# The end of the first mixer reordered, sample decays on another engine, and projections that begin with the tokens' high part

### What does this kernel compute?

```python
def mixer_even(h, conv0, ssm0, w_in, ...):              # layer 0
    u, v, z, xbc, dt = jnp.split(h @ w_in, SPLIT0, axis=-1)
    u = jax.nn.gelu(u)
    v = layernorm(jax.nn.gelu(v), a_ln_g, a_ln_b)       # v rows of the samples are an output (av_sample)
    ya = chunk_spatial_gate(u, v, a_ws, a_bs)           # u * (tril(W_s[h]) @ v + b_s[h]), 8 heads, chunks of 128
    ...
    y, ssm_new = ssd_scan(...)                          # the samples: s = exp(dt*a) * s + dt*x*B, y = C s
    yb = group_rmsnorm(y * jax.nn.silu(z), b_norm, 2)   # two groups of 512 columns
    out = jnp.concatenate([ya, yb], axis=-1) @ w_out

x = x + rmsnorm(m, norm_mix_post); h = rmsnorm(x, norm_x_pre)
x = x + rmsnorm(cross_attend(h, mem_k, mem_v, wq, wo))  # then swiglu (layer 0) or top-2-of-8 experts (layer 1)
```

### What does the change do?

The sample's v rows get a buffer of their own, and their copy no longer waits for the stores of `kv_tile`. The second head group's squares and their sums move ahead of those rows and of the spatial-gate heads. Each of these heads gets one bias product over both chunks, 256 columns, in place of two of 128. The decay of the samples' states moves from GpSimd (one operation per sample) to ScalarE (eight per sample). GpSimd waits for the last head before the first attention's caches are loaded, for all stores of the memory projections, and for the last `xo0` product before the next mixer's states are loaded. At the first quarter columns (`c0 == 0`) of the projections in `PARTS`, TensorE does a pair of chunks at a time: both products with the tokens' high part for all tiles, as each high part is there, then those with the low part.

```diff
-        av_o = at(SC + 6336, D, NB)
+        av_o = at(SC + 16580, D, NB)
...
-            pool.wait_ge(S("exc_ready"), 1)
             for b in range(NB + 1):
-                if b < NB:
-                    pool.wait_ge(S(f"state_loaded{b % 4}"), 16 * (b // 4 + 1))
-                    g.tensor_tensor(s0[b % 4], s0[b % 4], exc[:, :, b:b + 1].broadcast_to([P, DC, P]), ALU.mult) \
-                        .then_inc(S("s0_decayed"), 1)
...
             pool.wait_ge(S("gate_done"), 1)
+            pool.wait_ge(tile_done, done(n_of("mixA", 7)))
...
-                pool.wait_ge(S("kv_stored"), 64 * (l + 1))
+                pool.wait_ge(S("kv_stored"), 128)
...
                     pool.wait_ge(S("v_cache_used"), NB)
+                    pool.wait_ge(tile_done, done(n_of("xo0", 7)))
                     for b in range(NB):
                         g.dma_start(s_raw[b], a["state_hgrn"][0, b].rearrange("h k v -> k h v")) \
...
-                        for i in range(nt):
-                            b = take(n + i) if k0 == 0 else bank(n + i)
-                            for k in range(2):
-                                c = k0 + k
-                                if ready is not None and c0 == 0 and i == 0:
-                                    ready(c)
-                                part = slice(k * width + i * P, k * width + (i + 1) * P)
-                                mm(b[:, 0:T], hi[:, part], hi_x(c), start=(c == 0), stop=False)
-                                mm(b[:, 0:T], hi[:, part], lo_x(c), start=False, stop=False)
-                                last = mm(b[:, 0:T], lo[:, part], hi_x(c), start=False, stop=(c == chunks - 1))
...
+                        if c0 == 0 and name in PARTS:
+                            for c in (k0, k0 + 1):
+                                pe.wait_ge(S("x_hi_made"), PARTS[name] + c + 1)
+                                for i in range(nt):
+                                    b = take(n + i) if c == 0 else bank(n + i)
+                                    part = slice((c - k0) * width + i * P, (c - k0) * width + (i + 1) * P)
+                                    mm(b[:, 0:T], hi[:, part], hi_x(c), start=(c == 0), stop=False)
+                                    mm(b[:, 0:T], lo[:, part], hi_x(c), start=False, stop=False)
+                            for c in (k0, k0 + 1):
+                                pe.wait_ge(S("x_lo_made"), PARTS[name] + c + 1)
+                                for i in range(nt):
+                                    part = slice((c - k0) * width + i * P, (c - k0) * width + (i + 1) * P)
+                                    last = mm(bank(n + i)[:, 0:T], hi[:, part], lo_x(c), start=False, stop=(c == chunks - 1))
+                                    if c == chunks - 1:
+                                        last.then_inc(tile_done, 1)
...
             project_kv(7, 0), project_kv(7, 1)
+            for g in range(2):
+                for c in range(4):
+                    pe.wait_ge(S("yz_squares"), 4 * g + c + 1)
+                    last = mm(ps[:, 4 + 2 * g, 0:T], ones, HT[:, 4 * g + c, :], start=(c == 0), stop=(c == 3))
+            last.then_inc(S("gate_done"), 1)
...
                 b = take(n_of("mixA", h))
+                mm(split(b[:, 0:TP], 2), ones[32:33, :], bsr[:, h * P:(h + 1) * P].unsqueeze(1).broadcast_to([1, 2, P]),
+                   start=True, stop=False, skip_group_check=True)
                 for j in range(2):
-                    mm(b[:, j * P:(j + 1) * P], v_tm[:, j, h * P:(h + 1) * P], wsT[:, h, :], start=True, stop=False)
-                    last = mm(b[:, j * P:(j + 1) * P], ones[32:33, :], bsr[:, h * P:(h + 1) * P], start=False, stop=True)
+                    last = mm(b[:, j * P:(j + 1) * P], v_tm[:, j, h * P:(h + 1) * P], wsT[:, h, :], start=False, stop=(j == 1),
+                              skip_group_check=True)
                 last.then_inc(tile_done, 1)
-            for g in range(2):
-                for c in range(4):
-                    pe.wait_ge(S("yz_squares"), 4 * g + c + 1)
-                    last = mm(ps[:, 4 + 2 * g, 0:T], ones, HT[:, 4 * g + c, :], start=(c == 0), stop=(c == 3))
-            last.then_inc(S("gate_done"), 1)
...
+            def decay(b_):
+
+                act.wait_ge(S(f"state_loaded{b_ % 4}"), 16 * (b_ // 4 + 1))
+                for c in range(DC):
+                    last = f(s0[b_ % 4][:, c, :], s0[b_ % 4][:, c, :], ACT.Copy, scale=exc[:, c, b_:b_ + 1])
+                last.then_inc(S("s0_decayed"), 1)
+
+            act.wait_ge(S("exc_ready"), 1)
+            decay(0), decay(1)
...
                 f(U[:, c, :], b[:, 0:T], ACT.Gelu_apprx_tanh).then_inc(empty["a"], 1)
+                if c == 3:
+                    decay(2), decay(3), decay(4)
+                if c == 5:
+                    decay(5)
...
             kv_out(4)
+            decay(6)
             kv_out(5)
+            decay(7)
...
-            kv_out(7)
-            act.wait_ge(S("kv_stored"), 128)
-            copies("avT", [av_o[:, i * 512:(i + 1) * 512] for i in range(2)], lambda b: b[0:NB, :])
             act.wait_ge(S("yz_ready"), 1)
             for c in range(DC):
                 f(HT[:, c, :], Z[:, c, :], ACT.Square).then_inc(S("yz_squares"), 1)
+            kv_out(7)
+            copies("avT", [av_o[:, i * 512:(i + 1) * 512] for i in range(2)], lambda b: b[0:NB, :])
             first_hi("out0")
```

More of the change, by code:

```diff
@@ L818, in _, with project_split @@
             at_quarter = [0]
-            def project_split(name, cols, hi_x, lo_x, ready=None, chunks=DC, sums=None, beside=None):
+            def project_split(name, cols, hi_x, lo_x, chunks=DC, sums=None, beside=None):
                 n = n_of(name)
@@ L832, in project_split @@
                         _, hi, lo = quarter_of(q)
-                        for i in range(nt):
-                            b = take(n + i) if k0 == 0 else bank(n + i)
-                            for k in range(2):
-                                c = k0 + k
-                                if ready is not None and c0 == 0 and i == 0:
-                                    ready(c)
-                                part = slice(k * width + i * P, k * width + (i + 1) * P)
-                                mm(b[:, 0:T], hi[:, part], hi_x(c), start=(c == 0), stop=False)
-                                mm(b[:, 0:T], hi[:, part], lo_x(c), start=False, stop=False)
-                                last = mm(b[:, 0:T], lo[:, part], hi_x(c), start=False, stop=(c == chunks - 1))
-                            if k0 + 2 == chunks:
-                                last.then_inc(tile_done, 1)
-                            elif i == nt - 1:
-                                last.then_inc(part_used, 1)
+                        if c0 == 0 and name in PARTS:
[13 more added lines that the diff above has]
+                                        last.then_inc(tile_done, 1)
+                            if k0 + 2 < chunks:
+                                last.then_inc(part_used, 1)
+                        else:
+                            for i in range(nt):
+                                b = take(n + i) if k0 == 0 else bank(n + i)
+                                for k in range(2):
+                                    c = k0 + k
+                                    part = slice(k * width + i * P, k * width + (i + 1) * P)
+                                    mm(b[:, 0:T], hi[:, part], hi_x(c), start=(c == 0), stop=False)
+                                    mm(b[:, 0:T], hi[:, part], lo_x(c), start=False, stop=False)
+                                    last = mm(b[:, 0:T], lo[:, part], hi_x(c), start=False, stop=(c == chunks - 1))
+                                if k0 + 2 == chunks:
+                                    last.then_inc(tile_done, 1)
+                                elif i == nt - 1:
+                                    last.then_inc(part_used, 1)
@@ L859, in token_lo @@
                 return x_lo[:, c, :]
[L861 to L866, removed]
             def project_kv(g, half):
@@ L1096, in _ @@
                 b = take(n_of("mixA", h))
+                mm(split(b[:, 0:TP], 2), ones[32:33, :], bsr[:, h * P:(h + 1) * P].unsqueeze(1).broadcast_to([1, 2, P]),
+                   start=True, stop=False, skip_group_check=True)
                 for j in range(2):
-                    mm(b[:, j * P:(j + 1) * P], v_tm[:, j, h * P:(h + 1) * P], wsT[:, h, :], start=True, stop=False)
-                    last = mm(b[:, j * P:(j + 1) * P], ones[32:33, :], bsr[:, h * P:(h + 1) * P], start=False, stop=True)
+                    last = mm(b[:, j * P:(j + 1) * P], v_tm[:, j, h * P:(h + 1) * P], wsT[:, h, :], start=False, stop=(j == 1),
+                              skip_group_check=True)
                 last.then_inc(tile_done, 1)
-            for g in range(2):
-                for c in range(4):
-                    pe.wait_ge(S("yz_squares"), 4 * g + c + 1)
```

(14 more changed lines are left out.)

### What did one profiled run look like?

One profiled execution on the slowest core, in us unless ns is written; L12 is line 12 of the kernel. 1 busy time (PEld: TensorE's weight loads), 2 busy tenths in 40 slices (PEclk: granted clock), 3 DMA queues, 4 the chain that ended last, 5 costly groups with the idle time before them and its releaser, 6 DMA issues.

```text
span 2150.2 us, 30071 instructions
## 1 busy us (share of the span) xinstructions
PE 1998.5 (93%) x10789; PEld 1640.9 (76%) x10789; DVE 1497.0 (70%) x2172; ACT 1216.3 (57%) x1609; POOL 143.3 (7%) x171
## 2 busy tenths in 40 slices
PE   7989998898899988978877999999999999999996
PEld 5774646775799988967466888888888888888875
DVE  2404654564566457555545999999999999999997
ACT  3331122432544455444235888888888887888875
POOL 2000211002000000211100000000000000000110
PEclk9999997997999999979787999999999999999998
DMA  5323674656454534676617999999999999999992
GB/s 146 135 101 127 205 223 137 231 169 223 144 190 157 196 125 142 217 229 251 231 40 288 383 352 396 371 383 374 376 374 372 381 369 391 365 384 374 375 384 112
DMA packets 236095, 560.25 MB, mean 261 GB/s; under 512 B 10662, under 2 KB 13954, under 8 KB 236006
## 3 DMA queue, kind: packets, MB, share of 16 engines
q1 hardware_dynamic: 213422, 474.87, 61.7%
q0 software_dynamic: 22592, 84.26, 11.6%
HBM read 529.57 MB, written 29.62 MB: 260 GB/s over the span
## 4 chain that ended last, share of the span: by engine, by line
PE 82%; DVE 8%; DMA 5%; ACT 2%; issue 2%; POOL 1%; DVEq 0%; ACTq 0%; POOLq 0%
PE banks L1392 9%; PE banks L1394 9%; PE banks L1393 9%; PE banks L840 6%; PE banks L841 6%; PE banks L842 6%; PE banks L808 6%; PE banks L874 5%; PE banks L1385 5%; PE banks L1383 5%; PE banks L1384 5%; PE banks L894 2%; DMA arena<-in_state_hgrn 1%; PE banks L1402 1%; DVE arena L2085 1%
## 5 line engine op out<-in xcount | busy, mean ns | idle before, releaser
L2418 DVE TENSOR_TENSOR weight_parts<-arena,weight_parts 128x1024 fp32r<-128x1024 f32 x672 | 805.7, 1232 | 63.4 <-ACT weight_parts L1748 32.6
L1748 ACT ACTIVATE weight_parts<-arena 128x1024 fp32r<-128x1024 f32 x672 | 700.9, 1061 | 145.9 <-PE banks L1394 92.1
L1392 PE MATMUL banks<-weight_parts,token_parts 128*128 128x512 f32 x896 | 356.2, 398 | 7.9 <-DVE weight_parts L2418 7.9
L1394 PE MATMUL banks<-weight_parts,token_parts 128*128 128x512 f32 x896 | 350.2, 391 | 0.0
L1393 PE MATMUL banks<-weight_parts,token_parts 128*128 128x512 f32 x896 | 349.5, 390 | 0.0
L840 PE MATMUL banks<-token_parts,weight_parts 128*128 128x264 f32 x992 | 296.6, 299 | 41.6 <-DVE token_parts L1843 22.7
L1441 ACT ACTIVATE weight_parts<-arena 128x1024 fp32r<-128x1024 f32 (+1 forms) x158 | 161.0, 1034 | 240.4 <-PE banks L842 128.7
L841 PE MATMUL banks<-token_parts,weight_parts 128*128 128x264 f32 x992 | 290.7, 293 | 0.0
L842 PE MATMUL banks<-token_parts,weight_parts 128*128 128x264 f32 x992 | 290.3, 293 | 0.0
L1799 DVE TENSOR_TENSOR weight_parts<-arena,weight_parts 128x1024 fp32r<-128x1024 f32 (+1 forms) x158 | 184.9, 1196 | 131.9 <-ACT weight_parts L1441 131.5
L840 PEld LDWEIGHTS banks<-token_parts,weight_parts 128*128 128x128 f32 x992 | 195.9, 197 | 48.5 <-issue 28.7
(11 more groups left out here) (451 smaller groups left out, 2390.6 us busy)
## 6 DMA issues: line engine op xcount, KB each, us to landing
arena<-in_moe_w_gate SPq DMA_DIRECT2D x112, 1024.0 KB, 7.6
arena<-in_moe_w_up SPq DMA_DIRECT2D x112, 1024.0 KB, 8.0
arena<-in_moe_w_down SPq DMA_DIRECT2D x112, 1024.0 KB, 7.4
arena<-in_ev_w_in SPq DMA_DIRECT2D x18, 1024.0 KB, 4.8
arena<-in_cache_mem_k POOLq DMA_DIRECT2D x16, 1024.0 KB, 5.5
arena<-in_cache_mem_v POOLq DMA_DIRECT2D x16, 1024.0 KB, 5.4
arena<-in_od_w_in SPq DMA_DIRECT2D x16, 1024.0 KB, 5.5
arena<-in_ffn_w_gate SPq DMA_DIRECT2D x10, 1024.0 KB, 5.0
```

Of the source, the lines that this page charges most:

```text
L1392: mm(out, xh, hi[:, cols], start=(c == 0), stop=False)
L1394: last = mm(out, xl, hi[:, cols], start=False, stop=(c == DC - 1))
L1748: f(wr_[:, q % QRING, 0, :], quarter(q), ACT.Copy).then_inc(S("hi_made"), 1)
L2418: TT(wr_[:, q % QRING, 1, :], quarter(q), wr_[:, q % QRING, 0, :].bitcast(F32), ALU.subtract) \
```

### What were the times without the change?

| | |
|---|---|
| time, median of 3 (lowest to highest) | 2157.45 us (2155.34 to 2157.52) |
| profiled execution, its own time and its span | 2151.82 us, 2150.2 us |
| granted TensorE clock, mean | 0.947 |
| busy share: PE, PEld, DVE, ACT, POOL | 93%, 76%, 70%, 57%, 7% |
| chain that ended last: PE, DVE, DMA, ACT | 82%, 8%, 5%, 2% |

### What did the forecast say?

TensorE was taken to bound the stretch, 90% busy over the first 1,150 us. Savings of 17.5 us (mixer end), about 5.6 (norms), about 1 (second mixer's output) and 3.8 (state loads) sum to 27.9: 2129.5 us, range 2118 to 2143.

### Did it help?

Change in run time: -1.4%.

| | before | after |
|---|---|---|
| time, median of 4 (lowest to highest) | 2156.39 us (2151.47 to 2157.52) | 2121.95 us (2120.78 to 2127.22) |
| profiled execution, its span | 2150.2 us | 2120.3 us |
| granted TensorE clock, mean, in the profiled execution | 0.947 | 0.955 |

The ratio is 0.9864, 95% interval 0.9842 to 0.9885: the changed kernel is 1.4% faster, by 25 to 34 us. The medians of the table lie 34.4 us apart; the ratio, by which the experiments are compared, makes it 29. The forecast was 2129.5 us.

What follows compares the result with a forecast made beforehand.

Steps and rivals of the forecast that it cites:

- the end of the first mixer: From the last memory product's store to the output projection: 33.9 us before, 16.4 with the change, so 17.5 us saved.
- the low clock in the heads: Spatial-gate heads: after the 6.25 us stand matmul pairs take 0.80 instead of 0.49 us; without a stand eight heads take 11.2.
- the halved bias products: Spatial-gate heads: eight at 1.77 us less a fifth for these products, 11.2 us in all.
- The start on the high part: Projections after a norm: starting on the high part gains 1.5 us each, about 5.6 us at four norms.
- the second mixer's output: Output projection of the second mixer: starting on the high part gains about 1 us.
- The state loads: Loads moved behind xo0: this takes away a stand of 3.8 us at that projection's weights.
- The decays: Moved from GpSimd to ScalarE, which is mostly idle there: they cost nothing on the path.
- The slower way: First mixer: 64 decays in ScalarE's queue hold TensorE's banks 20.5 us, losing the 17.5 too, about 2167.5 us; slower 0.05.

### Why was the prediction right, point by point?

The forecast of 27.9 us less was right in direction and size: the measured ratio is 25 to 34 us less, and the two traces differ by 29.9 us, of which 2.5 lie ahead of anything the change touches and are not its doing.

**The main cause is the end of the first mixer**, from the last memory product to the first product of the output projection: 34.6 us before, 15.9 after. The forecast had 17.5 us saved there, and 18.6 were. It named the wait: the sample rows' copy waited for a store of 6.61 us, and TensorE stood 6.25 us. That stand is about 6.3 of the 18.6 us; the square sums, now ahead of the heads and at the higher clock, are 2.9, and the eight heads 9.4 (20.7 us before, 11.3 after). Three parts are needed together. With the shared buffer alone put back, the stretch took 24.0 us; with the square sums alone behind the heads again, 25.7 us, since ScalarE's queue holds the copy for a weight block even without the store; with two bias products per head, 23.8 us. The four kernels that have all three parts took 15.8 to 19.2.

**One step in it was wrong though its number came out:** that the low clock in the heads came of the stand, so that without the stand they run at the higher clock. The forecast had 6.5 us of the heads saved that way (from 20.7 to eight at 1.77 us, 14.2) and a fifth of the rest, 2.9 us, by the halved bias products. With two bias products per head and no stand the heads took 19.2 us: the clock fell 5.4 us after the first head, as in the kernel before, where it fell 5.8 us after it and a stand lay there. So in that trace the missing stand saved 1.5 us of the heads' own time, and the merged bias product 4.5 to 8.0 us against the kernels that have it. At the higher clock alone it would be 3.2 us (1.66 us a head against 1.26); the rest is that more of the shorter heads are done before the clock falls.

That the heads were forecast at 11.2 us and took 11.3 is therefore partly luck. In the changed kernel the clock fell in the seventh head. In two kernels with the same heads and no stand over 0.43 us it fell in the fourth, and the heads took 14.2 and 14.6 us. So the gain here varies by about 3 us between traces, and what decides when the clock falls was not isolated. The 1.77 us a head that the forecast starts from is also more than the 1.66 us that the first head took in the trace before.

**The start on the high part: right at the start, perhaps smaller in all.** The forecast was 1.5 us at each of four norms and 1 us at the second mixer's output, 6.6 us. At each norm the stand went from 5.68 to 4.28 us, 1.4 us. With the old order of products put back, the way from the end of the first output projection to the experts took 737.5 us, against 730.9 to 733.5 in five kernels with the new order: 3.9 to 6.5 us. At the second mixer's output most is given back in all kernels but one: the way to its first product is 0.8 to 2.1 us shorter than the old order's 35.1 to 35.4, but its products then take 33.1 to 33.2 instead of 32.4 to 32.5 us. The changed kernel's own trace has the 2.1, and there more than 1 us is left, as forecast.

**The state loads: the right mechanism, too small a size.** The forecast took only the stand of 3.8 us at the attention's output weights. That projection took 30.5 us before and 24.8 after, so 5.7 us: behind the stand the granted clock was 0.50 for 3.4 us, and this belongs to its price. With the wait for the loads alone taken out it took 32.4 us, with a stand of 4.03 us.

**The decays: right.** Their move to ScalarE was forecast to cost nothing on the path and to bring nothing. With them back on GpSimd, TensorE's stretch from the `u` projection to the last memory product was 101.7 us as with the change, though VectorE's update beside them took 3.71 instead of 1.23 us.

**The slower way did not come.** It had the 64 decays hold TensorE's banks for 20.5 us. ScalarE took them in 8 groups of 2.4 us and no bank was held up: that stretch of 101.7 us is the same with and without them.

### What carries over to other kernels?

Before putting a low clock down to a stand, look for a kernel with the same work and no stand: here the clock fell within the gate heads either way, and shorter heads ahead of the fall were worth more than the clock that the missing stand was to give back. When a copy waits in a queue, look for what else stands ahead of it; its own buffer alone would have left a stand of 3.6 us, and work that was due anyway, put into that place, removed it. A bulk load that nobody needs yet was here best held until the weights for the next projection had landed.

### What did the runs show of the hardware?

- The granted clock fell to 0.50 in the gate heads in all eight traces, between 4.6 and 8.8 us after the first head: within a stand in the three that have one of over 3 us, and with TensorE at least 92% busy by the records, up to the fall, in the five others. In the kernel with two bias products per head, the window of the heads' first 5.4 us shows it busy throughout at 1.00, the next 13 us busy throughout at 0.50. The heads are pairs of short float32 products with weight loads that fill about 70% of the time. The Trainium skill, "TensorE: Matmul & The Clock Gate", section "What's actually happening", has the gate follow how busy the engine has been lately. The trace before agrees at the attention's output projection, where a stand of 3.78 us ends at 543.5 us and the clock is at 0.50 from 544.9 us; the fall inside the heads, without a stand, is not explained by busy time as the profile counts it. The rows of these windows, first of the kernel with two bias products and then of the kernel before:

```profile
338.10:343.50 5.40, 5.40 (x29) 3.86 (x28) 4.28 (x10) 2.86 (x5) 0.53 (x1) 1.00 0.45 142
344.30:357.30 13.00, 13.00 (x38) 8.96 (x37) 3.42 (x8) 1.69 (x4) 0.00 (x0) 0.50 0.15 59
```

```profile
543.50:544.90 1.40, 1.40 (x11) 1.40 (x12) 0.64 (x1) 1.40 (x6) 0.00 (x0) 1.00 1.03 323
544.90:548.30 3.40, 3.40 (x18) 3.40 (x17) 1.23 (x1) 1.17 (x2) 0.00 (x0) 0.50 0.70 216
```

- A VectorE addition of two operands in SBUF took 3.71 us while GpSimd did a product of 1.92 us beside it, and 1.23 us without. The Trainium skill, "SBUF — State Buffer", section "SBUF: two separate sides", says that such a VectorE operation and a GpSimd operation share a pair of ports that one holds for a whole instruction. The trace agrees that one waits for the other: the addition that starts at 258.14 us ends at 261.85, 1.1 us after GpSimd's product. Its record starts before that product's, while GpSimd still issues a load, so the wait of 2.48 us is longer than the 1.92; whether the issuing holds VectorE as well is not shown. The rows of GpSimd:

```profile
257.93 0.89 POOL L598 DMA_DIRECT2D arena<-in_state_ssm  x1
258.84 1.92 POOL L611 TENSOR_TENSOR arena<-arena 128x1024 f32<-128x1024 f32 x1
```
